# DeltaNet depthwise convolution: four VectorE passes replaced by diagonal-weight matmuls on TensorE

## The edit

For q, k and v of DeltaNet, the copy behind the carried columns is written as bf16. VectorE builds, for each block, four 128 x 128 diagonal matrices of the weights in one tensor_tensor, and four matmuls with the shifted reads accumulate the convolution in a PSUM bank, for each segment by itself. Silu reads that bank. The last three columns of every segment are copied a second time, in f32, for the carry and the output state; the carry of a sample stream goes through a small f32 buffer. The other branch's convolution is as it was.

```diff
+            def conv_unit_pe(g, Wv, wr, consume):
...
+                def tile_gen(j):
+                    sub = (j % nb, nb)
+                    gj = g * 4 + j
+                    bk, br = fm_proj(NT, Wv, wr, j, sub)
...
+                            S.dma("pool", lambda e, j=j, si=si, src=src: e.dma_start(out=hx4[:, j, si, :], in_=src.rearrange("r p -> p r")),
+                                  None, reads=[], writes=[(hxr, j)])
+                            v_copy(xhb4[:, j, si, 0:3], hx4[:, j, si, :], [(hxr, j)], [(xhr, j)], eng="pool")
+                    bk3 = bk[:, 0:NT].rearrange("p (s t) -> p s t", s=nseg)
+                    act(lambda e, bk3=bk3, j=j: e.copy(out=xhb4[:, j, :, 3:3 + L], in_=bk3), [br], [(xhr, j)])
+                    act(lambda e, bk3=bk3, j=j: e.copy(out=xt4[:, j, :, :], in_=bk3[:, :, L - 3:L]), [br], [(xtr, j)])
...
+                    dgv, dgr = cvs["dg"][j % nb]
+                    dg3 = dgv.rearrange("p (k c) -> p k c", k=4)
+                    v_tt(dg3, identb[:].unsqueeze(1).to_broadcast([128, 4, 128]),
+                         dncw[:, :, gj - 4:gj - 3].to_broadcast([128, 4, 128]), ALU.mult, ["identb", "dncw"], [dgr])
+                    yield
+                    b2, b2r = P(sub)
+                    for si in range(nseg):
+                        for k in range(4):
+                            mm(b2[:, si * L:(si + 1) * L], dg3[:, k, :], xhb4[:, j, si, k:k + L], k == 0, k == 3, [dgr, (xhr, j)], [b2r])
...
+                    yield
+                    cvv, cvr = cvs["cv"][j % nb]
+                    yield from consume(j, cvv, cvr, sub, nb, b2[:, 0:NT], b2r)
...
-            conv_alloc(2)
+            conv_alloc_pe(2)
...
-                def f(j, cvv, cvr, sub, nb):
-                    a_act(cvv, cvv, AF.Silu, [cvr], [cvr])
+                def f(j, cvv, cvr, sub, nb, src, srcr):
+                    a_act(cvv, src, AF.Silu, [srcr], [cvr])
...
-            conv_unit(1, Wv, wr, qk_consume(True))
+            conv_unit_pe(1, Wv, wr, qk_consume(True))
```

More of the change, by code:

```diff
@@ L1140, in conv_unit, with conv_alloc_pe @@
                 interleave([(lambda j=j: tile_gen(j)) for j in range(4)], nb)
+            def conv_alloc_pe(nbuf):
+                cvs["nbuf"] = nbuf
+                xh, xhr = A.alloc("xh", 4 * nseg * (3 + L), BF16)
+                cvs["xhb4"] = xh.rearrange("p (j s t) -> p j s t", j=4, s=nseg)
+                cvs["xhr"] = xhr
+                xt, xtr = A.alloc("xt", 4 * nseg * 3, F32)
+                cvs["xt4"] = xt.rearrange("p (j s t) -> p j s t", j=4, s=nseg)
+                cvs["xtr"] = xtr
+                hx, hxr = A.alloc("hx", 4 * nseg * 3, F32)
+                cvs["hx4"] = hx.rearrange("p (j s t) -> p j s t", j=4, s=nseg)
+                cvs["hxr"] = hxr
+                cvs["dg"] = [A.alloc("dg%d" % i, 4 * 128, BF16) for i in range(nbuf)]
+                cvs["cst"] = [A.alloc("cst%d" % i, 128, F32) for i in range(2)]
+                cvs["cv"] = [A.alloc("cv%d" % i, NT, F32) for i in range(nbuf)]
+                cvs["n"] = 0
@@ new lines, in conv_unit_pe @@
+            def conv_unit_pe(g, Wv, wr, consume):
+                xhb4, xhr = cvs["xhb4"], cvs["xhr"]
+                xt4, xtr = cvs["xt4"], cvs["xtr"]
+                hx4, hxr = cvs["hx4"], cvs["hxr"]
+                nb = cvs["nbuf"]
+                def tile_gen(j):
+                    sub = (j % nb, nb)
+                    gj = g * 4 + j
+                    bk, br = fm_proj(NT, Wv, wr, j, sub)
+                    for si, sg in enumerate(SEGS):
+                        seq = sg["seq"]
+                        if sg["prev_same"]:
+                            continue
+                        if seq == 0:
+                            if sg["start"]:
+                                v_memset(xhb4[:, j, si, 0:3], 0.0, [(xhr, j)], eng="pool")
+                            else:
+                                v_copy(xhb4[:, j, si, 0:3], hcar[:, gj, :], [("hcar", gj)], [(xhr, j)], eng="pool")
+                        else:
+                            src = st_dc[seq - 1][:, (gj - 4) * 128:(gj - 3) * 128]
+                            S.dma("pool", lambda e, j=j, si=si, src=src: e.dma_start(out=hx4[:, j, si, :], in_=src.rearrange("r p -> p r")),
[4 more added lines that the diff above has]
+                    act(lambda e, bk3=bk3, j=j: e.copy(out=xt4[:, j, :, :], in_=bk3[:, :, L - 3:L]), [br], [(xtr, j)])
+                    ks = [si for si, sg in enumerate(SEGS) if sg["prev_same"]]
+                    if ks:
+                        k0, k1 = ks[0], ks[-1] + 1
+                        v_copy(xhb4[:, j, k0:k1, 0:3], xhb4[:, j, k0 - 1:k1 - 1, L:L + 3], [(xhr, j)], [(xhr, j)], eng="pool")
+                    p_last = max([si for si, sg in enumerate(SEGS) if sg["seq"] == 0])
+                    if not SEGS[p_last]["end"]:
+                        v_copy(hcar[:, gj, :], xt4[:, j, p_last, :], [(xtr, j)], [("hcar", gj)], eng="pool")
+                    dgv, dgr = cvs["dg"][j % nb]
[7 more added lines that the diff above has]
+                            mm(b2[:, si * L:(si + 1) * L], dg3[:, k, :], xhb4[:, j, si, k:k + L], k == 0, k == 3, [dgr, (xhr, j)], [b2r])
+                    for si, sg in enumerate(SEGS):
+                        seq = sg["seq"]
+                        if sg["end"]:
+                            bt, btr = P(sub)
+                            tr(bt[0:3, 0:128], xt4[:, j, si, :], ident, [(xtr, j), "c128"], [btr])
+                            cv_, cvr_ = cvs["cst"][cvs["n"] % 2]
+                            cvs["n"] += 1
+                            act(lambda e, bt=bt, cv_=cv_: e.copy(out=cv_[0:3, :], in_=bt[0:3, 0:128]), [btr], [cvr_])
+                            dd = (o_dc[0][0] if seq == 0 else o_dc[1][seq - 1])[:, (gj - 4) * 128:(gj - 3) * 128]
+                            S.dma("pool", lambda e, dd=dd, cv_=cv_: e.dma_start(out=dd, in_=cv_[0:3, :]), None, reads=[cvr_], writes=[])
+                    yield
+                    cvv, cvr = cvs["cv"][j % nb]
+                    yield from consume(j, cvv, cvr, sub, nb, b2[:, 0:NT], b2r)
+                interleave([(lambda j=j: tile_gen(j)) for j in range(4)], nb)
@@ L1229, in qk_consume, with v_consume @@
                 return f
-            def v_consume(j, cvv, cvr, sub, nb):
-                a_act(vF3[:, j, :], cvv, AF.Silu, [cvr], [vFr])
+            def v_consume(j, cvv, cvr, sub, nb, src, srcr):
+                a_act(vF3[:, j, :], src, AF.Silu, [srcr], [vFr])
                 yield
             Wv, wr = W.next(("odd_in", 2))
-            conv_unit(1, Wv, wr, qk_consume(True))
+            conv_unit_pe(1, Wv, wr, qk_consume(True))
             Wv, wr = W.next(("odd_in", 3))
-            conv_unit(2, Wv, wr, qk_consume(False))
+            conv_unit_pe(2, Wv, wr, qk_consume(False))
             Wv, wr = W.next(("odd_in", 4))
-            conv_unit(3, Wv, wr, v_consume)
+            conv_unit_pe(3, Wv, wr, v_consume)
             gate3, gater = al3("gate", F32)
```

## What the kernel has to compute

```python
def causal_conv(x, buf, w):
    T = x.shape[1]
    xp = jnp.concatenate([buf.astype(x.dtype), x], axis=1)
    y = sum(xp[:, j:j + T] * w[j] for j in range(CONV_W))      # CONV_W = 4
    return y, xp[:, -(CONV_W - 1):]

# in odd_mixer
    qkv, dn_conv_new = causal_conv(jnp.concatenate([dq, dk, dv], axis=-1), dn_conv.astype(f32),
                                   p['dn_conv_w'][j])
    qkv = jax.nn.silu(qkv)
    q, k, v = split_cols(qkv, [DN_HEADS * DN_DK, DN_HEADS * DN_DK, DN_HEADS * DN_DV])
    q = l2norm(q.reshape(B, T, DN_HEADS, DN_DK)) * (DN_DK ** -0.5)
    k = l2norm(k.reshape(B, T, DN_HEADS, DN_DK))
```

## The kernel as it stood

| | |
|---|---|
| time, median of 2 runs | 10243.12 us (10225.0 to 10261.23) |
| profiled execution | 10237.18 us, span 10235.6 us |
| busy share of the span | PE 70%, DVE 38%, ACT 28%, POOL 3% |
| chain that ended last | PE 56%, DMA 14%, DVE 12%, ACT 10%, issue 6% |
| mean granted clock of the cores | 0.788 to 0.794 |

### Its profile

The page is one execution under the profiler, slowest core; times in us unless marked ns, Lnnn a source line. Parts: engine busy times, 40 slices in busy tenths (PEclk is TensorE's granted clock), DMA queues, the critical chain, the costliest instruction groups (busy, mean ns, idle before and its releaser), DMA issues.

```text
span 10235.6 us, 140054 instructions; the slowest of 8 cores (10162.4 to 10235.6 us)
## 1 busy us (share of the span) xinstructions
PE 7168.8 (70%) x38220; PEld 3883.1 (38%) x38220; DVE 3935.1 (38%) x7059; ACT 2866.6 (28%) x4827; POOL 260.4 (3%) x589
## 2 busy tenths in 40 slices
PE   0426868696788678786869678867776777685736
PEld 0213444343433343344434443335444434443414
DVE  0113344344344443444434434444344334433323
ACT  0003242314222331324231422233133221413122
POOL 0000000000000000000000000000000000000020
PEclk9867858796788768885979678876887779597857
DMA  8888404250333214240515033322442335052402
GB/s 106 141 125 138 116 11 132 64 142 27 96 96 101 71 51 125 69 114 11 142 54 147 23 99 93 106 66 60 121 112 72 97 95 151 19 159 69 129 15 82
DMA packets 1488598, 934.46 MB, mean 91 GB/s; under 512 B 54368, under 2 KB 1473824, under 8 KB 1484368
## 3 DMA queue, kind: packets, MB, share of 16 engines
q1 hardware_dynamic: 1468400, 794.40, 28.1%
q0 software_dynamic: 19424, 131.11, 7.9%
HBM read 993.78 MB, written 107.84 MB: 108 GB/s over the span
## 4 chain that ended last, share of the span: by engine, by line
PE 56%; DMA 14%; DVE 12%; ACT 10%; issue 6%; DVEq 0%; POOL 0%; ACTq 0%; POOLq 0%; SPq 0%
PE ps L431 54%; DMA sb_wring<-b_ffn_w_in 5%; DVE sb_arena L445 3%; DMA b_ffn_w_in<-ffn_w_in 3%; DVE sb_arena L453 3%; ACT sb_arena L442 2%; DMA b_ffn_w_out<-ffn_w_out 2%; ACT L442 2%; PE ps L434 1%; DVE sb_hn L453 1%; DMA b_even_w_in<-even_w_in 1%; DVE sb_s_dn L453 1%; DMA sb_arena<-st_dc 1%; DVE sb_s_hg L453 1%; ACT sb_arena L1396 1%
## 5 line engine op out<-in xcount | busy, mean ns | idle before, releaser
L431 PE MATMUL ps<-sb_hn,sb_wring 128*128 128x512 bf16 (+1 forms) x16128 | 3578.0, 385 | 667.1 <-DMA sb_wring<-b_ffn_w_in 201.4
L431 PEld LDWEIGHTS ps<-sb_hn,sb_wring 128*128 128x128 bf16 x16128 | 1636.5, 103 | 2519.2 <-issue 1096.7
L431 PE MATMUL ps<-sb_arena,sb_wring 128*128 128x512 bf16 (+1 forms) x7488 | 1539.0, 369 | 146.4 <-DVE sb_arena L453 130.3
L445 DVE TENSOR_TENSOR sb_arena<-ps,sb_rt 128x512 f32<-128x512 f32 (+1 forms) x1584 | 1011.3, 645 | 1259.4 <-PE ps L431 1250.8
L442 ACT ACTIVATE sb_arena<-sb_arena 128x512 f32<-128x512 f32 (+5 forms) x1272 | 733.6, 579 | 2281.8 <-DVE sb_arena L445 2165.6
L431 PEld LDWEIGHTS ps<-sb_arena,sb_wring 128*128 128x128 bf16 x7488 | 743.1, 100 | 944.8 <-issue 217.2
L445 DVE TENSOR_TENSOR sb_arena<-sb_arena 128x512 bf16<-128x512 f32 (+3 forms) x1254 | 798.5, 640 | 538.9 <-ACT sb_arena L442 454.7
L431 PE MATMUL ps<-sb_arena 128*64 128x64 bf16 (+5 forms) x4224 | 527.7, 251 | 608.7 <-ACT sb_arena L868 208.1
L431 PEld LDWEIGHTS ps<-sb_arena 64*128 64x128 bf16 (+3 forms) x4224 | 353.0, 125 | 793.0 <-issue 693.4
L442 ACT ACT_TABLE_LOAD x353 | 452.9, 1283 | 616.7 <-PE ps L431 269.1
L453 DVE SCALAR_TENSOR_TENSOR sb_x_sb<-ps,sb_x_sb 128x512 f32<-128x512 f32 (+1 forms) x288 | 186.3, 647 | 1022.8 <-PE ps L431 1022.8
(11 more groups left out here) (130 smaller groups left out, 4385.2 us busy)
## 6 DMA issues: line engine op xcount, KB each, us to landing
sb_wring<-b_ffn_w_in SPq DMA_DIRECT2D x792, 512.0 KB, 4.1
sb_wring<-b_ffn_w_out SPq DMA_DIRECT2D x144, 1408.0 KB, 7.8
sb_wring<-b_even_w_in SPq DMA_DIRECT2D x72, 1024.0 KB, 5.4
sb_wring<-b_odd_w_in SPq DMA_DIRECT2D x54, 1024.0 KB, 5.3
b_ffn_w_in<-ffn_w_in POOLq DMA_DIRECT2D x16, 2816.0 KB, 29.3
b_ffn_w_out<-ffn_w_out POOLq DMA_DIRECT2D x44, 512.0 KB, 6.8
sb_wring<-b_even_w_out SPq DMA_DIRECT2D x36, 512.0 KB, 3.8
sb_wring<-b_odd_w_out SPq DMA_DIRECT2D x36, 512.0 KB, 3.7
```

The source lines that it names most:

```text
L431: return pe(lambda e: e.matmul(out, lhsT=lhsT, rhs=rhs, start=start, stop=stop), r, w)
L445: return S.op(eng, lambda e: e.tensor_tensor(out=out, in0=in0, in1=in1, op=op), r, w)
```

## Timing with the edit

The kernel now needs 0.76% less time.

The changed kernel took 10161.86 us (median; 10141.76 to 10214.15) beside 10250.84 us for the kernel before on the same chip: ratio 0.9924, 95% interval 0.9901 to 0.9947, so about 78 us less. The profiled execution took 10166.6 us, its slowest core 10165.1 us.

A forecast was written before the change was run, and what follows sets the result against it. It took the chain of a block pair, no engine being full, as the bound: about 2.5 x 18 = 45 us gained, clock up to 50, last tile giving back 10 to 20, so about 60 less: 10185 us, range 10100 to 10250.

The forecast's parts named there:

- No engine is full in this stretch; a pair of blocks is a chain: In q, k and v: projection, copy, convolution, silu and square, ones matmul; the next pair's projection starts only behind it.
- About 280 us leave VectorE and not all is gained: VectorE loses 324 scalar_tensor_tensors and 108 tensor_scalars, about 2.7 us a block, some 280 us; only part is gained.
- A pair of q waits for GpSimd and gains 2 us behind that: In q, copies wait for GpSimd, 6.2 us after the projections start; behind that the chain loses about 2 us.
- k gains 0.5 us a pair: In k, a pair's chain of 12.44 us becomes about 11.9, a gain of 0.5 us.
- the 11.9 of the prediction: k's chain: 5.6 us projections, about 1.4 first convolution, 1.28 table load, 2.7 silu and square, under 1 ones matmul and waits.
- v is near even: In v, four projections and convolutions on TensorE replace VectorE's work, so about nothing is gained.
- A higher clock gives up to 50 us: If denser TensorE work keeps its clock higher, projections at 0.30 us or less give about 1 us more a pair, up to 50.
- The sum of 60 us: Whole kernel: about 60 us less expected, from the q and k pairs, the clock and the last tile's loss.
- The last tile gives back 10 to 20 us: In the last tile, 24 short matmuls for each block cost 10 to 20 us of the gain.

The follow-up runs named there:

- both edits: Kernel before with VectorE's three scalar_tensor_tensor passes left out and four extra matmuls put in for each DeltaNet block, first eight tiles: 10135.02 us, ratio 0.9846.

## Review

### Why the prediction was right, and where its sum was not

The main cause of the measured 78 us: VectorE's convolution passes stood on the chain that sets the pace of q, k and v, and matmuls that are shorter and partly hidden took their place. In the first eight tiles the stretch of q, k and v (from the last scan of the LRU branch to the first DeltaNet chunk matmul) fell by 83 us (559 to 476). With three of VectorE's four passes left out and nothing put in, it fell by 119 us and the kernel by about 136; with the new matmuls issued twice it grew again by 69. Where the points below name one tile, it is the 512-token tile of the timelines on core 4, whose stretch fell from 72.38 to 61.45 us.

- **No engine is full in this stretch; a pair of blocks is a chain.** Right. Leaving the passes out shortened the stretch with TensorE no busier than before, and adding matmuls without leaving passes out shortened it by 3 us of 559.
- **About 280 us leave VectorE and not all is gained.** Right: VectorE's busy time fell by 202 us net of the diagonal builds (108 of 0.68 us), and the kernel by 78.
- **A pair of q waits for GpSimd and gains 2 us behind that.** Nearly right, with a naming slip: the pair of 14.95 us, from 2415.53 to 2430.48, was called one of q. It is k's first pair, whose copies wait for GpSimd's casts of q's second pair (which itself took 14.94 us). Its gain was put at 2 us and measured 1.5 (13.44 us after). What is missing is in that wait, as the fence below this list shows: the first copy starts 6.66 us after the projections and not 6.20, behind a cast of the carried columns of 0.64 us where a copy had taken 0.18. The cast falls into the time of the diagonal builds; whether they slow it, no run shows.
- **k gains 0.5 us a pair.** Too small: k's second pair fell by 1.7 us (12.44 to 10.71), to 1.2 below the 11.9 of the prediction. Half of that is the step that put the first block's convolution on the chain at 1.4 us, 7.0 with the projections. It takes 1.03 us and runs while ScalarE still copies the second block, so the chain goes from that copy straight into the table load, 6.37 us after the pair's start. The other half lies behind: from the table load to the next pair 4.34 us, where 5.0 had been put.
- **v is near even.** This is the step that failed most: v fell by 4.95 us in the one tile (18.53 to 13.58), nearly half of the 10.93 us that this tile's stretch lost. The prediction priced TensorE at 0.30 to 0.39 us a matmul, and in v eight projections took 1.8 to 2.4 us and a convolution 1.03. It also left out what stood behind VectorE: after four blocks in a row VectorE still had to make the operand of the first chunk matmul, and TensorE idled 8.89 us for it. The changed kernel has that operand ready 4.8 us before it is read.
- **A higher clock gives up to 50 us.** In the stretch it gave next to nothing that the traces show. The mean clock did rise, from 0.68 of 2.4 GHz to 0.79, but hardly in the projections, which were to get faster by it: in k's second pair their clock was 0.68 before and after, and they took 5.25 and 5.09 us; in v the first two blocks' took 5.6 and 5.3 us, the last two blocks' 3.62 and 3.61 (medians over 30 to 40 tiles of the eight cores). With matmuls added and VectorE's passes kept the mean clock rose to 0.735, and the stretch stayed at 72.1 us a tile against 72.3. The Trainium skill ("TensorE: Matmul & The Clock Gate", What's actually happening) says that throttled is the default state and activity releases it; this agrees with the clock's rise from 0.68 to 0.735 there. Where the projections did run faster, in the kernel with the new matmuls issued twice (3.62 us and not 5.03), k's second pair took 11.41 us and not 10.71, and TensorE waited 1.59 us in it for the diagonal build.
- **The sum of 60 us.** It came near the 78 us in part by luck. The four pairs of q and k gave 5.98 us in the one tile, where 5 had been put. v, put at nothing, gave 4.95, and the clock, which had to bring some 30 us to make 60 of 45 and the last tile's loss, gave next to nothing in the stretch: two errors that nearly cancel.
- **The last tile gives back 10 to 20 us.** The size was right (18 us, 165 to 183), the reason, 24 short matmuls for each block, was not. Those of a block take 1.44 us, less than the passes that they replaced there (0.42 + 2.06). What grew is GpSimd's queue, as the last two fences below show.

GpSimd's step for the carried columns of k's first pair and the copy behind it: before (the copy started at 2421.73), then the changed kernel from the pair's start on:

```profile
2421.46 0.18 POOL L456 COPY sb_arena<-sb_hcar 128x3 f32<-128x3 f32 x1
```

```profile
2372.01 4.93 PE L431 MATMUL ps<-sb_hn,sb_wring 128*128 128x512 bf16 x16
...
2377.94 0.64 POOL L456 CAST sb_arena<-sb_hcar 128x3 bf16<-128x3 f32 x1
...
2378.67 0.59 ACT L1183 CAST sb_arena<-ps 128x512 bf16<-128x512 f32 x1 [3.34 <-POOL sb_arena L456]
```

The carried columns of v's first block in the last tile, before and then after. POOL lines are GpSimd's DMA issues and casts, the ACT line is the copy that waits for them:

```profile
9894.95 0.79 POOL L1101 DMA_DIRECT2D sb_arena<-st_dc  x1 [0.59 <-POOL sb_arena L456]
...
9898.07 0.80 POOL L1101 DMA_DIRECT2D sb_arena<-st_dc  x1 [2.33 <-DMA sb_arena<-st_dc]
...
9901.16 0.48 ACT L1103 COPY sb_arena<-ps 128x384 f32<-128x384 f32 x1 [1.16 <-DMA sb_arena<-st_dc]
...
9902.07 0.42 DVE L449 TENSOR_SCALAR sb_arena<-sb_arena,sb_dncw 128x384 f32<-128x384 f32 x1 [1.34 <-POOL sb_arena L456]
...
9902.59 2.06 DVE L453 SCALAR_TENSOR_TENSOR sb_arena<-sb_arena,sb_dncw 128x384 f32<-128x384 f32 x3
9903.10 0.76 POOL L1101 DMA_DIRECT2D sb_arena<-st_dc  x1 [0.56 <-POOL sb_arena L456]
```

```profile
9811.42 0.80 POOL L1179 DMA_DIRECT2D sb_arena<-st_dc  x1 [0.38 <-issue]
...
9814.14 0.18 POOL L456 CAST sb_arena<-sb_arena 128x3 bf16<-128x3 f32 x1 [1.93 <-DMA sb_arena<-st_dc]
...
9814.92 0.80 POOL L1179 DMA_DIRECT2D sb_arena<-st_dc  x1 [0.59 <-POOL sb_arena L456]
...
9818.31 0.48 ACT L1183 CAST sb_arena<-ps 128x384 bf16<-128x384 f32 x1 [2.77 <-POOL sb_arena L456]
...
9819.27 1.44 PE L431 MATMUL ps<-sb_arena 128*128 128x64 bf16 x24 [2.39 <-POOL sb_arena L456]
...
9820.95 0.76 POOL L1179 DMA_DIRECT2D sb_arena<-st_dc  x1 [0.34 <-issue]
```

From the first DMA of this block to the first of the next it is 8.15 us before (9894.95 to 9903.10) and 9.53 after (9811.42 to 9820.95): each sample stream's columns now land in a buffer and are cast from there, in the same queue. With twelve blocks, 1.4 us each would be 17 us; on core 4 the 24 loads start within 150.2 us before and 164.1 after, 14 us more. That is read from the trace; no run took the casts out, so it is likely and not shown.

Left open: the 12 us that the DeltaNet chunks behind the stretch lost in eight tiles. The clock of their first 20 us rose from 0.60 to 0.90, which fits, but they lost 10 us as well when the passes were left out, with that clock at 0.66.

### What to carry to other kernels

Ask of a slow pass which engine waits at its end, and of its replacement whether it falls into time that the chain spends elsewhere: four matmuls, 1.03 us together, vanished behind a copy where passes of about 2.9 us a block had been waited for. Count also what stands behind the pass in its own queue, since the next stage may start from there. And before a higher mean clock is called a gain, look at the clock of the very matmuls that are waited for: it may have risen only in matmuls that nobody waits for.

### What the runs showed of the hardware

Leaving VectorE's passes out raised TensorE's granted clock in the stretch from 0.68 to 0.736 with no matmul added, as much as eight added matmuls a pair did (0.735): the same matmuls then lay in 56 us and not in 72. Within a pair the clock is not even. With the matmuls added, on core 4, the projections of k's second pair had 0.56, after TensorE had idled 5.88 us and, one matmul later, 1.10 us, and the added matmuls right behind them 1.00, the level of 2.4 GHz.

The steps behind the stretch are not alike: their first 20 us had 0.60 in the kernel before, 0.61 with the matmuls added and 0.66 with the passes left out, where TensorE idled for VectorE just before (8.89, 6.20 and 3.13 us on core 4). They had 0.90 or more in the changed kernel, with its new matmuls issued twice and with both edits, where TensorE was fed with matmuls nearly to the end and idled 0.9 us or less (medians).

A table load in front of silu took 1.28 us, as the Trainium skill ("ScalarE: Activation LUTs", What ACT_TABLE_LOAD costs) states for the load itself. That section adds a drain of about 1.38 us to every switch; in the changed kernel the load starts 0.02 us after the end of the instruction before it (2391.64 + 0.16 to 2391.82) and silu follows 0.01 us after its end (2391.82 + 1.28 to 2393.11), so no drain of that size shows here.
